# Rotating the dilated queries and keys of block 1 two chunks at a time

**Profile.** One profiled execution on the slowest core, in us unless ns is written; L12 is line 12 of the kernel. 1 busy time (PEld: TensorE's weight loads), 2 busy tenths in 40 slices (PEclk: granted clock), 3 DMA queues, 4 the chain that ended last, 5 costly groups with the idle time before them and its releaser, 6 DMA issues.

```text
span 1340.1 us, 24822 instructions
## 1 busy us (share of the span) xinstructions
PE 1312.4 (98%) x9818; PEld 1262.3 (94%) x9818; DVE 1009.8 (75%) x1849; ACT 824.2 (62%) x1679; POOL 506.1 (38%) x248
## 2 busy tenths in 40 slices
PE   9999899999999999999999999999998999999997
PEld 9999799999999999999989999999998999999997
DVE  4573545859999888899878788998768846888843
ACT  6563646545455888888755565555656666666552
POOL 4745466678901000000024454334103453763442
PEclk9999999999999999999999999999998999999999
DMA  8433345555656555545579999999763544555552
GB/s 305 142 111 111 112 140 175 166 170 185 193 195 207 181 173 159 173 159 172 167 254 329 343 347 322 342 336 329 265 212 118 164 136 143 173 170 176 173 189 95
DMA packets 74299, 268.36 MB, mean 200 GB/s; under 512 B 8252, under 2 KB 8636, under 8 KB 74184
## 3 DMA queue, kind: packets, MB, share of 16 engines
q1 hardware_dynamic: 64968, 233.22, 52.0%
q0 software_dynamic: 9216, 33.56, 6.7%
HBM read 265.70 MB, written 1.05 MB: 199 GB/s over the span
## 4 chain that ended last, share of the span: by engine, by line
PE 80%; DVE 13%; ACT 4%; issue 1%; DMA 1%; POOL 0%; SPq 0%; DVEq 0%; ACTq 0%
PE PS L601 80%; DVE SPL L1515 2%; ACT SPL L1077 2%; DMA RAW<-in_ev 1%; DVE ub L2214 1%; DVE ixu L1805 1%; DVE Ssc L1799 1%; DVE ixu L1796 1%; DVE ub L2210 1%; DVE ub L2207 0%; DVE bias L1594 0%; DVE top L1802 0%; DVE top L1793 0%; DVE HF L1532 0%; DVE qpc L1845 0%
## 5 line engine op out<-in xcount | busy, mean ns | idle before, releaser
L1077 ACT ACTIVATE SPL<-RAW 128x1024 fp32r<-128x1024 f32 x432 | 456.3, 1058 | 350.1 <-PE PS L601 337.9
L601 PE MATMUL PS<-HS,SPL 128*128 128x224 f32 (+2 forms) x4016 | 543.9, 294 | 6.6 <-DVE SPL L1515 3.7
L601 PEld LDWEIGHTS PS<-HS,SPL 128*128 128x128 f32 x4016 | 512.1, 191 | 20.8 <-DVE SPL L1515 7.0
L2237 POOL TENSOR_TENSOR SPL<-RAW,SPL 128x1024 fp32r<-128x1024 f32 x148 | 359.5, 2433 | 348.3 <-ACT SPL L1077 348.2
L1515 DVE TENSOR_TENSOR SPL<-RAW,SPL 128x1024 fp32r<-128x1024 f32 x284 | 354.2, 1249 | 159.6 <-ACT SPL L1077 158.1
L601 PE MATMUL PS<-asp,SPL 128*128 128x448 f32 (+1 forms) x2048 | 322.1, 320 | 2.7 <-DVE SPL L1515 1.5
L601 PEld LDWEIGHTS PS<-asp,SPL 128*128 128x128 f32 x2048 | 307.7, 190 | 16.7 <-DVE SPL L1515 1.8
L2267 POOL DMA_INDIRECT rows<-in_er,RS x16 | 27.9, 1745 | 281.9 <-PE PS L601 250.1
L601 PE MATMUL PS<-HXb,SPL 128*128 128x256 f32 x720 | 90.0, 284 | 1.7 <-DVE SPL L1515 1.2
L601 PEld LDWEIGHTS PS<-HXb,SPL 128*128 128x128 f32 x720 | 87.5, 188 | 3.0 <-DVE SPL L1515 2.0
L1290 ACT ACTIVATE oh<-oh,T3f 128x128 f32<-128x128 f32 x224 | 71.4, 404 | 0.0
(11 more groups left out here) (286 smaller groups left out, 1477.2 us busy)
## 6 DMA issues: line engine op xcount, KB each, us to landing
RAW<-in_dense SPq DMA_DIRECT2D x176, 512.0 KB, 3.5
RAW<-in_eu SPq DMA_DIRECT2D x128, 512.0 KB, 3.5
RAW<-in_ev SPq DMA_DIRECT2D x128, 512.0 KB, 5.8
bias<-in_nab SPq DMA_DIRECT2D x2, 768.0 KB, 8.3
XT<-in_xT SPq DMA_DIRECT2D x4, 256.0 KB, 5.7
out_y<-HF SPq DMA_DIRECT2D x4, 256.0 KB, 2.2
c<-in_c SPq DMA_DIRECT2D x1, 960.0 KB, 9.4
c<-in_c SPq DMA_DIRECT2D x1, 512.0 KB, 4.8
```

What stands on the lines that cost most here:

```text
L601: return e.matmul(out, l, r, start=start, stop=stop, skip_group_check=skip)
L1077: e.activation(spl(n)[0], raw(n), ACT.Copy).then_inc(*up("act_high", ("hi", n)))
L2237: e.tensor_tensor(lo, raw(n), hi.bitcast(f32), ALU.subtract).then_inc(*up("pool_low", ("lo", n)))
```

**Starting point.**

| stretch, us | PE busy | DVE busy | ACT busy | POOL busy | granted clock | DMA share |
|---|---|---|---|---|---|---|
| 0 to 1340 | 1312.38 | 1009.83 | 824.16 | 506.12 | 0.99 | 0.59 |
| 55 to 118, the change's stretch | 63.00 | 40.47 | 37.77 | 33.33 | 1.00 | 0.35 |
| 69 to 90, inside it | 21.00 | 19.05 | 13.92 | 9.55 | 1.00 | 0.30 |

**Task.**

```python
proj = h @ w_in[i]
qa, ka, va, qd, kd, vd, gate_na, gate_dil = jnp.split(proj, splits, axis=-1)
qa = rms_norm(qa.reshape(B, S, NA_HEADS, HEAD_DIM), qk_norm_na[i, 0])
ka = rms_norm(ka.reshape(B, S, NA_HEADS, HEAD_DIM), qk_norm_na[i, 1])
out_na = neighbourhood_attention(qa, ka, va, na_rel_bias[i])
qd = partial_rotary(rms_norm(qd.reshape(B, S, n_dil_heads, HEAD_DIM), qk_norm_dil[i, 0]), pos)
kd = partial_rotary(rms_norm(kd.reshape(B, S, n_dil_heads, HEAD_DIM), qk_norm_dil[i, 1]), pos)
...
outs, lses = [], []
for g, (window, dilation) in enumerate(DIL_CONFIGS):
    o_g, lse_g = dilated_window_attention(qd[:, :, g], kd[:, :, g], vd[:, :, g], window, dilation)
```

**Patch.** "dq" no longer comes once a step for one chunk, but in every second step for two. In such a step TensorE does both rotations and then both sums, and VectorE both cosine multiplies, both sine multiplies and both adds. The last pair, chunks 10 and 11, stands where chunk 11 stood, behind the first part of "vd".

```diff
-        if n:
-            yield "dq", n - 1
+        if n % 2 == 0 and n:
+            yield "dq", (n - 2, n - 1)
...
-    yield from (("vd", 0), ("dq", 11), ("vd", 1), ...
+    yield from (("vd", 0), ("dq", (10, 11)), ("vd", 1), ...
...
                 elif what == "dq":
-                    ps = take("scr1", "rot", i)
-                    w.wait_ge(*at("qksq", 8 + i))
-                    mm(ps[:, 0:256], con("permd"), qkd[:, i, :]).then_inc(*up("pe_rotate", ("full", "rot", i)))
-                    qk_sum(8 + i)
+                    for n in i:
+                        ps = take("scr1", "rot", n)
+                        w.wait_ge(*at("qksq", 8 + n))
+                        mm(ps[:, 0:256], con("permd"), qkd[:, n, :]).then_inc(*up("pe_rotate", ("full", "rot", n)))
+                    for n in i:
+                        qk_sum(8 + n)
...
                 elif what == "dq":
-                    w.wait_ge(*at("qksq", 8 + i))
                     w.wait_ge(*at("c1"))
-                    e.scalar_tensor_tensor(rotm[i % 2], psum("qkd", i)[:, 0:256], col("qdil" if i < 6 else "kdil"),
-                                           c1v["cosd"], ALU.mult, ALU.mult).then_inc(
-                        *up("dve_rotate", ("cosed", i), ("ev", "qkd", i)))
-                    ps = psum("rot", i)[:, 0:256]
-                    w.wait_ge(*at("full", "rot", i))
-                    e.tensor_tensor(ps, ps, c1v["sind"], ALU.mult).then_inc(*up("dve_rotate", ("sined", i)))
-                    w.wait_ge(*at("sined", i))
-                    e.tensor_tensor(qkd[:, i, :], ps, rotm[i % 2],
-                                    ALU.add).then_inc(*up("dve_rotate", ("rotated", i), ("ev", "rot", i)))
+                    for n in i:
+                        w.wait_ge(*at("qksq", 8 + n))
+                        if n >= 2:
+                            w.wait_ge(*at("rotated", n - 2))
+                        e.scalar_tensor_tensor(rotm[n % 2], psum("qkd", n)[:, 0:256], col("qdil" if n < 6 else "kdil"),
+                                               c1v["cosd"], ALU.mult, ALU.mult).then_inc(
+                            *up("dve_rotate", ("cosed", n), ("ev", "qkd", n)))
+                    for n in i:
+                        ps = psum("rot", n)[:, 0:256]
+                        w.wait_ge(*at("full", "rot", n))
+                        e.tensor_tensor(ps, ps, c1v["sind"], ALU.mult).then_inc(*up("dve_rotate", ("sined", n)))
+                    for n in i:
+                        w.wait_ge(*at("sined", n))
+                        e.tensor_tensor(qkd[:, n, :], psum("rot", n)[:, 0:256], rotm[n % 2],
+                                        ALU.add).then_inc(*up("dve_rotate", ("rotated", n), ("ev", "rot", n)))
```

More of the change, by code:

```diff
@@ L157, in first_steps @@
             yield "lam", 0
-    yield from (("vd", 0), ("dq", 11), ("vd", 1), ("stat", 1), ("lam", 1), ("vd", 2), ("ft", 1), ("vd", 3), ("fk", 1),
+    yield from (("vd", 0), ("dq", (10, 11)), ("vd", 1), ("stat", 1), ("lam", 1), ("vd", 2), ("ft", 1), ("vd", 3), ("fk", 1),
                 ("dsc", 0), ("vd", 4), ("dsc", 1), ("vd", 5), ("dsc", 2), ("bna", 0), ("bna", 1), ("dex", 0), ("bna", 2),
```

**Outcome.** Change in run time: +0.57%.

The changed kernel took 1349.33 us (median of 5 runs, 1349.14 to 1350.37) against 1343.85 us before (5 runs, 1339.88 to 1344.65). The ratio is 1.0057, 95% interval 1.0041 to 1.0073: slower by about half a per cent, and clear of the noise.

The account below looks back on a forecast made before the run. The prediction took TensorE as the bound in this stretch; stalls of 4.7 us, with the pairs 5.3 us, led to a forecast of 1348.9 us, between 1345.5 and 1351.5 us.

Parts of the forecast that it names:

- The clock: Projections 3, 5 and 7: only the waits were priced, 4.7 us in all; no term for a lower clock behind them.
- Where the kernel is bound: From 55 to 118 us TensorE's instructions touch, so any wait should reach the end, with no later room to recover it.
- The waits: Projections 3, 5, 7 wait for the cosine multiply behind the scores in steps 2, 4, 6: 1.7, 1.5, 1.5 us.
- The pairs: TensorE's rotations and sums for two chunks: about 1.9 us together against 1.80 us apart, six pairs adding 0.6 us.
- The way it named to a time that is not slower: Six dropped switches between projection and small matmuls each give back about 0.5 us, 3 us in all, leaving 1346 us.
- The time: Whole kernel: 1348.9 us, between 1345.5 and 1351.5 us; chances faster 0.05, within 0.3% 0.34, slower 0.61.

**Why the prediction was right about the wait and wrong about its price.**

The main cause: a bank of the projections came free too late. VectorE's cosine multiply of the first chunk of a pair, which hands the bank back, moved into the next step, behind the masking and maxima of two heads' scores. TensorE, until then without a gap, stood waiting for it three times, and each time the next projection ran mostly at the lower clock. With the cosine multiply alone put back into every step, and all else left paired, the kernel took 1340.80 us against 1341.42 us before (ratio 0.9993, interval 0.9983 to 1.0004), while the change with it took 1349.33 us (ratio 1.0057).

The stretch of the twelve chunks, from the start of the second projection to the first matmul behind the last pair, splits the loss into terms:

| kernel | stretch, us | what is added |
|---|---|---|
| before | 111.48 - 55.45 = 56.03 | |
| changed, cosine multiply put back into every step | 112.70 - 56.08 = 56.62 | 0.6: the first pair |
| changed, the waits filled with matmuls that nobody reads | 116.58 - 55.29 = 61.29 | 4.7: the three waits |
| changed | 122.48 - 56.57 = 65.91 | 4.6: the lower clock behind them |

- The clock: missed, and this is the step that failed. The prediction priced a wait at its own length and put nothing beside it for the matmuls that follow. After each wait the next projection took 4.62 us instead of 3.05 us at a mean granted clock of 0.62, three times about 1.57 us, or 4.7 us (4.6 us by the table): a term as large as the waits. With the three waits filled by matmuls that nobody reads, the projections started as late as before, but the clock stayed at 1.00 and they took 3.1 us. In the Trainium skill, "TensorE: Matmul & The Clock Gate", the section "A second HAM failure mode: psum-queue depth-cycling" tells of a kernel whose short stops between groups of matmuls, as it cycles through banks, send the clock back and forth. This trace agrees: gaps of 1.13 and 1.52 us at a bank, and 0.62 behind each.
- Where the kernel is bound: right in the main. The prediction said that TensorE works without a gap there, that any wait would reach the end, and that no later stage could take it back. Behind the stretch the changed kernel was 122.48 - 112.70 = 9.8 us later than the one with the cosine multiply put back, and the spans of the two differ by 1347.4 - 1338.1 = 9.3 us, so later stages took back 0.5 us of it.
- The waits: right. It forecast 1.7, 1.5 and 1.5 us, 4.7 in all, ahead of projections 3, 5 and 7 (counted from 0) and none later. The idle gaps were 1.13, 1.52 and 1.52 us; counted as delay of the projection against the run with the cosine multiply put back they were 1.27 us and twice 1.67 us, together 4.6 us.
- The pairs: right in the sum, by luck. It forecast 0.1 us more for each of six pairs, 0.6 us in all. 0.6 us came, but at the first pair alone, with a wait of 0.35 us for the second rotation's bank that was not forecast. Later, two steps took 9.45 us with the pair and 9.46 us with a rotation and a sum in each: nothing either way. The way it named to a time that is not slower, 0.5 us back for each dropped switch between projection and small matmuls, was a price that no row gave, and the same two numbers refute it.
- The time: 1348.9 us was forecast and 1349.33 us came, and that they lie so close is luck, because errors met. The forecast's own terms, 4.7 us of waits and 0.6 us for the pairs on 1343.92 us, make 1349.2 us; the 0.3 us taken off are not explained. The sum left out 4.7 us. On the other side, the median it started from, 1343.92 us in three runs, stood above the 1341.42 us of 15 later ones, and the profiled execution before ran from 125 to 129 us at a mean clock of 0.70, which cost about 1.5 us that the changed kernel's did not pay. The ratio of all runs, 1.0057, is 7.6 us at 1341.42 us, half as much again as the 5.0 us forecast.

In the two profiled executions the account is this: the stretch is 65.91 - 56.03 = 9.9 us longer, and the changed kernel already came to it 56.57 - 55.45 = 1.1 us later. The 1.5 us at 125 us go off, which leaves 9.5 us. The spans differ by 1347.4 - 1340.1 = 7.3 us, so about 2.1 us came back later, in stages that the change does not touch. Most of this is no answer to the loss: with the cosine multiply put back the kernel was 129.39 - 129.09 = 0.3 us ahead of the kernel before at the same step, and 1340.1 - 1338.1 = 2.0 us ahead at the end, so it gained 1.7 us there with no wait to make up for. What makes these later stages differ was not followed up.

**What to carry to other kernels.**

When work is gathered into pairs, look for the instruction in it that hands a buffer back, and leave that one where it was: here the place of the cosine multiply decided between 1340.80 and 1349.33 us. On a TensorE without gaps, price a wait not by its length alone but ask whether the matmuls behind it will run at the lower clock; behind waits of 1.13 to 1.52 us they did here, and that doubled the price. A small buffer ring that shows no wait has slack only for the present order of steps.

**What was not expected of the hardware.**

A gap of 1.13 us at a bank, with the pair's small matmuls and a wait of 0.35 us just ahead of it, was followed by a projection at a mean granted clock of 0.62. With two banks instead of three and no pairs, gaps of 0.53 and 0.41 us were followed by projections of 3.08 and 3.10 us, the usual length. And the lower clock can come without a gap. From 125 to 145 us a projection stands behind 12 matmuls with weights of only 12 rows that take 2.9 to 3.0 us, and one step's scores. In the kernel before, with two banks, and with the waits filled with unread matmuls it took 4.20, 4.53 and 3.61 us, at mean granted clocks of 0.64 to 0.71; in the changed kernel and with the cosine multiply put back, where the same matmuls ran, it took 3.10 and 3.11 us. What decides between the two stayed open; in the kernel before it made about 1.5 us.
